# Hybrid mLSTM and S5 layer on 8 cores: five raw slots in the second value half, gate weights in 4 KB pieces, a later opening of the weight ring

## What was changed

The second value half goes through five raw slots instead of three: slots 3 and 4 lie in the first 16 KB of `xt_hi`, over tiles 0 to 3 and 3 to 7, which no unit reads any more at that point. `RAW1_SLOT` gives each unit its slot: unit 26 slot 3, unit 30 slot 4, unit 31 slot 3, units 27, 28 and 29 slots 2, 0 and 1. The loads of 26 and 30 wait for units 22 and 25 to be done (`X_DEAD`), the others for the last unit in their slot.

The gate units are cut another way: unit o i covers 256 rows x all 1024 gate columns, 256 pieces of 4 KB, and the new `gate_unit` multiplies two tiles of the input, each with two column halves that go to banks 0 and 7. Their order becomes o 0, o 1 after v 4, and so on in pairs.

The ring from unit 32 on opens from the end of unit 27 (`unit_done >= 28`) instead of unit 22, with its places in another order; `EARLY_LOADS` is gone, so units 32 to 34 are loaded behind unit 31.

```diff
-RAW3_PLACE = [5, 6, 7, 2, 0, 3, 1, 4, 8]
-RAW3_AFTER = [U_V + 11, U_V + 14, U_V + 17, U_GLU - 2, U_GLU - 1, U_GLU - 1] + [U_GLU] * 4
-EARLY_LOADS = {U_V + 13: U_GLU, U_V + 16: U_GLU + 1, U_V + 19: U_GLU + 2}
+RAW3_PLACE = [2, 0, 7, 1, 6, 3, 5, 4, 8]
+RAW3_AFTER = [U_GLU - 4, U_GLU - 3, U_GLU - 3, U_GLU - 2, U_GLU - 1, U_GLU - 1] + [U_GLU] * 4
+RAW1_SLOT = [n % RAW1 for n in range(U_GLU)]
+RAW1_SLOT[26], RAW1_SLOT[30], RAW1_SLOT[31] = 3, 4, 3
+RAW1_SLOT[27], RAW1_SLOT[28], RAW1_SLOT[29] = 2, 0, 1
+X_DEAD = {26: 23, 30: 26}
...
-            ("v", 4), ("o", 0), ("o", 4), ("v", 5), ("o", 1), ("o", 5), ("v", 6), ("o", 2), ("o", 6),
-            ("v", 7), ("o", 3), ("o", 7)]
+            ("v", 4), ("o", 0), ("o", 1), ("v", 5), ("o", 2), ("o", 3), ("v", 6), ("o", 4), ("o", 5),
+            ("v", 7), ("o", 6), ("o", 7)]
...
-    return n % RAW1 if n < U_GLU else RAW3_SLOT[n]
+    return RAW1_SLOT[n] if n < U_GLU else RAW3_SLOT[n]
...
+    raw1_at = [RING + 8 * KB * place for place in (0, 1, 2, 5, 6)]
+    raw1 = [at(f"raw1_{s}", [P, UNIT], place) for s, place in enumerate(raw1_at)]
...
+                if kind == "o":
+                    return w_in[2 * P * i:2 * P * (i + 1), COL_OG:COL_OG + DA].rearrange("(k p) n -> p k n", p=P), 2
...
-                if RAW1 <= n < U_GLU:
-                    sp.wait_ge(unit_done, n - RAW1 + 1)
+                if n in X_DEAD:
+                    sp.wait_ge(unit_done, X_DEAD[n])
+                elif RAW1 <= n < U_GLU:
+                    before = max(i for i in range(n) if RAW1_SLOT[i] == RAW1_SLOT[n])
+                    sp.wait_ge(unit_done, before + 1)
...
-            for n in range(U_S5 + 6, U_GLU):
-                load(n)
-                if n in EARLY_LOADS:
-                    load(EARLY_LOADS[n])
-            for n in range(U_GLU + len(EARLY_LOADS), U_FFN + 12):
+            for n in range(U_S5 + 6, U_FFN + 12):
                 load(n)
...
+            def gate_unit(n, u):
+
+                w = parts_of(n)
+                for i in range(4):
+                    k, c = divmod(i, 2)
+                    if c == 0:
+                        pe.wait_ge(lo_ready, 2 * n + k + 1)
+                    for wp, rp in PARTS:
+                        m = pe.matmul(psum[0:TO, OWN_BANK[c], :], xt[rp][:, 2 * u + k, T0:T], w[wp][:, 512 * i:512 * (i + 1)],
+                                      start=(u == 0 and k == 0 and wp == 0 and rp == 0),
+                                      stop=(u == 7 and k == 1 and wp == 1))
+                return m
...
-                    if j == 0:
-                        pe.wait_ge(q_evac, 1) if c else after_side(pe, "inputs", 7)
-                    row_unit(n, psum[0:TO, OWN_BANK[c], :], xt, slice(T0, T), 4 * j, j == 0, j == 3).then_inc(unit_done, 1)
+                    if u == 0:
+                        pe.wait_ge(q_evac, 1)
+                        after_side(pe, "inputs", 7)
+                    gate_unit(n, u).then_inc(unit_done, 1)
```

More of the change, by code:

```diff
@@ L170, in raw_use @@
     if n < U_GLU:
-        return n // RAW1 + 1
+        return RAW1_SLOT[:n + 1].count(RAW1_SLOT[n])
     return sum(RAW3_SLOT[i] == RAW3_SLOT[n] for i in range(U_GLU, n + 1))
@@ L222, in build @@
     hid_sq = const("hid_sq", [TO, 4])
-    raw1 = [at(f"raw1_{s}", [P, UNIT], RING + 8 * KB * s) for s in range(RAW1)]
-    lo1 = [at(f"lo1_{s}", [P, UNIT], RING + 8 * KB * s, F32R) for s in range(RAW1)]
+    raw1_at = [RING + 8 * KB * place for place in (0, 1, 2, 5, 6)]
+    raw1 = [at(f"raw1_{s}", [P, UNIT], place) for s, place in enumerate(raw1_at)]
+    lo1 = [at(f"lo1_{s}", [P, UNIT], place, F32R) for s, place in enumerate(raw1_at)]
     hi1 = [at(f"hi1_{s}", [P, UNIT], RING + 8 * KB * (RAW1 + s), F32R) for s in range(HI1)]
@@ L360, in sem @@
             return ctx.enter_context(nc.semaphore(name))
-        raw1_loaded = [sem(f"raw1_loaded{s}") for s in range(RAW1)]
+        raw1_loaded = [sem(f"raw1_loaded{s}") for s in range(RAW1 + 2)]
         raw3_loaded = [sem(f"raw3_loaded{s}") for s in range(RAW3)]
@@ L455, in unit_source @@
                 kind, i = VO_ORDER[n - U_V]
+                if kind == "o":
+                    return w_in[2 * P * i:2 * P * (i + 1), COL_OG:COL_OG + DA].rearrange("(k p) n -> p k n", p=P), 2
                 c, j = divmod(i, 4)
-                return rows_of(w_in, 4 * P * j, {"v": COL_V, "o": COL_OG, "q": 0}[kind] + 512 * c), 4
+                return rows_of(w_in, 4 * P * j, {"v": COL_V, "q": 0}[kind] + 512 * c), 4
             if n < U_OUT:
```

## What the kernel has to compute

```python
hm = rmsnorm(x, p['g_pre_mix'])
proj = hm @ p['w_in']                              # x: 512 prompt rows, 16 rows of each of 8 streams
qk, conv_new = causal_conv(proj[..., :o1], conv_buf, p['w_conv'], p['b_conv'])
v = proj[..., o1:o2]; og = proj[..., o2:o3]; u = proj[..., o5:]
c1, n1, m1, hs = mlstm(q, k, v, li, lf)            # by chunks
ys = s5(u)                                         # diagonal complex state space
out_a = rmsnorm_per_head(hs) * g_mh * sigmoid(og)
z = gelu(ys);  out_b = z * sigmoid(z @ p['w_glu'] + p['b_glu'])
mix = concatenate([out_a, out_b]) @ p['w_out']
x = x + rmsnorm(mix, g_post_mix);  hf = rmsnorm(x, g_pre_ffn)
x = x + rmsnorm((silu(hf @ w_gate) * (hf @ w_up)) @ w_down, g_post_ffn)   # d_ff = 5632
```

## The kernel as it stood

| | us |
|---|---|
| runs of the kernel before | 957.54, 961.2, 1019.75 (median 961.2) |
| the profiled execution, its own time | 963.7 |
| its span, slowest core (core 0) | 961.9 |
| span of the fastest core (core 1) | 941.6 |
| mean granted TensorE clock, core 0 | 0.956 |
| TensorE busy, core 0 | 871.5 |
| VectorE, ScalarE, GpSimd busy, core 0 | 656.2, 506.3, 236.8 |

### Its profile

The page is one execution under the profiler, slowest core; times in us unless marked ns, Lnnn a source line. Parts: engine busy times, 40 slices in busy tenths (PEclk is TensorE's granted clock), DMA queues, the critical chain, the costliest instruction groups (busy, mean ns, idle before and its releaser), DMA issues.

```text
span 961.9 us, 11634 instructions; the slowest of 8 cores (941.6 to 961.9 us)
## 1 busy us (share of the span) xinstructions
PE 871.5 (91%) x4512; PEld 626.4 (65%) x4512; DVE 656.2 (68%) x860; ACT 506.3 (53%) x666; POOL 236.8 (25%) x444
## 2 busy tenths in 40 slices
PE   1599999999979897879899989999999999998987
PEld 1377999889767675557546766566666666655654
DVE  1562487376216977537568588789888888877786
ACT  1542424244223442332686557876777776667664
POOL 0000494117974979880000100000000000000000
PEclk9699999999989998889899989999999999999989
DMA  9974227652252356743789979999999999999992
GB/s 143 178 83 135 45 44 72 61 66 67 48 85 89 87 128 157 175 123 108 299 277 343 315 245 327 337 347 339 326 347 344 331 335 348 339 323 342 341 380 77
DMA packets 56545, 205.80 MB, mean 214 GB/s; under 512 B 16041, under 2 KB 16245, under 8 KB 39642
## 3 DMA queue, kind: packets, MB, share of 16 engines
q1 hardware_dynamic: 55246, 199.84, 71.3%
q0 software_dynamic: 1056, 4.13, 1.8%
q10 hardware_dynamic: 188, 1.09, 0.3%
HBM read 203.23 MB, written 1.82 MB: 213 GB/s over the span
## 4 chain that ended last, share of the span: by engine, by line
PE 70%; DMA 15%; DVE 8%; ACT 4%; issue 1%; SPq 0%; DVEq 0%; ACTq 0%
PE psum L659 36%; PE psum L692 21%; DMA raw<-in_w_in 5%; DMA xrow<-in_x_rows 4%; PE psum L673 4%; DMA raw<-in_w_down 3%; DVE lo L1570 3%; DMA raw<-in_w_up 3%; PE psum L702 2%; ACT hi L1165 2%; DVE ud_lo L1707 1%; PE psum L747 1%; PE psum L738 1%; PE psum L756 1%; DVE ud_hi L1703 1%
## 5 line engine op out<-in xcount | busy, mean ns | idle before, releaser
L1570 DVE TENSOR_TENSOR lo<-raw,hi 128x1024 fp32r<-128x1024 f32 (+1 forms) x384 | 442.2, 1195 | 207.3 <-ACT hi L1165 206.6
L1165 ACT ACTIVATE hi<-raw 128x1024 fp32r<-128x1024 f32 (+1 forms) x384 | 371.1, 1016 | 217.5 <-PE psum L659 102.3
L692 PE MATMUL psum<-hi,xt_hi 128*128 128x512 f32 x320 | 138.3, 432 | 29.9 <-DVE lo L1570 21.0
L659 PE MATMUL psum<-hi,ht_hi 128*80 128x512 f32 x352 | 140.7, 400 | 6.5 <-ACT hid L1540 3.3
L659 PE MATMUL psum<-hi,ht_lo 128*80 128x512 f32 x352 | 139.9, 397 | 0.0
L659 PE MATMUL psum<-lo,ht_hi 128*80 128x512 f32 x352 | 139.7, 397 | 0.0
L692 PE MATMUL psum<-hi,xt_lo 128*128 128x512 f32 x320 | 132.8, 415 | 0.0
L692 PE MATMUL psum<-lo,xt_hi 128*128 128x512 f32 x320 | 131.6, 411 | 0.0
L692 PEld LDWEIGHTS psum<-hi,xt_hi 128*128 128x128 f32 x320 | 79.5, 248 | 42.6 <-DVE lo L1570 16.1
L692 PEld LDWEIGHTS psum<-lo,xt_hi 128*128 128x128 f32 x320 | 79.2, 247 | 9.6
L692 PEld LDWEIGHTS psum<-hi,xt_lo 128*128 128x128 f32 x320 | 79.6, 249 | 8.1
(11 more groups left out here) (394 smaller groups left out, 1095.3 us busy)
## 6 DMA issues: line engine op xcount, KB each, us to landing
raw<-in_w_down SPq DMA_DIRECT2D x44, 1024.0 KB, 28.0
raw<-in_w_in SPq DMA_DIRECT2D x32, 1024.0 KB, 10.8
raw<-in_w_gate SPq DMA_DIRECT2D x32, 1024.0 KB, 16.8
raw<-in_w_up SPq DMA_DIRECT2D x32, 1024.0 KB, 19.3
raw<-in_w_out SPq DMA_DIRECT2D x16, 1024.0 KB, 9.2
raw<-in_w_gate SPq DMA_DIRECT2D x16, 768.0 KB, 25.5
raw<-in_w_up SPq DMA_DIRECT2D x16, 768.0 KB, 25.1
xrow<-in_x_rows SPq DMA_DIRECT2D x4, 1024.0 KB, 32.1
```

Source lines behind the costliest of these rows:

```text
L659: m = pe.matmul(psum[0:TO, banks[c], :], row_tiles[rp][:, tile, :], w[wp][:, 512 * c:512 * (c + 1)], start=(first and wp == 0 and rp == 0) ...
L692: m = pe.matmul(psum[:, V_BANK[t], :], rows(rp, 4 * j + k, t), w[wp][:, 512 * k:512 * (k + 1)], start=(j == 0 and k == 0 and wp == 0 and r ...
L1165: act.activation(hi_of(n)[:, half], raw_of(n)[:, half], ACT.Copy).then_inc(hi_ready, 1)
L1570: dve.tensor_tensor(lo_of(n)[:, half], raw_of(n)[:, half], hi_of(n)[:, half].bitcast(F32), ALU.subtract).then_inc(lo_ready, 1)
```

## Expected

Bound: three-slot ring waits before units 26 and 29, plus half clock. Core 0 gains 3.1 + 1.7 + 4.7 + 2.8 = 12.3 us; the slower new span leaves 11.3, so 961.2 - 11.3 = 949.9, forecast 950 us, range 940 to 962.

## Measured

The kernel now needs 0.99% less time.

The changed kernel took 951.13 us (median of 4 runs, 949.55 to 951.69) against 959.96 for the kernel before beside it: a ratio of 0.9901, 95% interval 0.9886 to 0.9917. In a later comparison it was 0.988 (0.9862 to 0.9899, experiment 10). The forecast was 950 us in a range of 940 to 962.

What follows compares the result with a forecast made beforehand.

Steps and rivals of the forecast that it cites:

- Load of unit 26: Second value half: the earlier load removes the whole 3.14 us TensorE wait before unit 26, with 1.9 us to spare.
- Clock in unit 26: Unit 26's matmuls: the half-clock stretch beside the gap goes, 1.7 us; the one after the "exps" side task stays.
- Load of unit 29: Second value half: the earlier load removes all 4.68 us of TensorE's wait before unit 29, with 0.7 us to spare.
- Clock in unit 29: Unit 29's matmuls: the one half-clock stretch straddling the gap goes with it, worth 2.8 us.
- Rival A: Units 26 and 29: the split is late instead, or feed-forward transfers hold the end; no gain, 961 us; chance 0.14.
- Load of unit 23: Second value half: unit 23's load still waits for unit 20, so its 5.59 us idle time stays.
- Gate units, pieces, ring: Gate units' new order, their 4 KB pieces and the later opened ring: each counted as nothing, 0 us.
- GpSimd "stays near 432": Own states before the S5 outputs: GpSimd's end does not move; its 12 us cover ends only beyond twice the gain.
- Feed-forward: Feed-forward part: takes as long as before, just earlier, since TensorE sets the instant its transfers start.
- Rival C: Feed-forward part: cores drawing at once lower the transfer rate from 340 to 315 GB/s, slower at 970 us; chance 0.06.
- B: Rival: longer pieces also end unit 23's wait and its half-clock stretch, both unit 26 stretches go; 940 us; chance 0.10.
- The sum: Whole kernel: 12.3 us gained on core 0, 10.2 on core 3, 11.3 less in the time, so 950 us.

Runs made afterwards that it cites:

- experiment 10: The changed kernel itself, measured again against the kernel before in a later comparison: ratio 0.988 (0.9862 to 0.9899).
- Experiment 3: The changed kernel, but the load of unit 26 waits for unit 23 as before: ratio 0.9935 to the kernel before.
- Experiment 4: The changed kernel, but the loads of units 29 and 30 wait for unit 26: ratio 0.9979 to the kernel before.
- experiment 5: The kernel before with 14 and 20 filler matmuls in the idle time ahead of units 26 and 29: ratio 0.9955, 4.3 us less.
- experiment 7: The changed kernel, but SP issues nothing behind unit 23's load until it has landed: ratio 0.985 to the kernel before, 947.51 us.
- experiment 1: The changed kernel with five slots but the old gate units (2 KB pieces, old order): ratio 0.9873 to the kernel before, 948.75 us.
- experiment 2: The kernel before, three slots and early ring loads kept, with only the new gate units in 4 KB pieces: ratio 1.0007.
- experiment 6: The kernel before, on three slots, with only the ring opened late (units 32 to 34 loaded behind unit 31): ratio 1.0001.
- Experiment 8: The changed kernel with units reordered to v4 o0 v5 o1 v6 o2 o3 v7 o4 to o7: ratio 0.9819 to the kernel before, 944.04 us.
- experiment 9: Experiment 8's kernel with VectorE splitting unit 24 before its third own step and units 29, 30 between late own steps: ratio 0.983 to the kernel before, 944.37 us.

## Afterwards

### Why the prediction was right or wrong

**Bound.** Right: the ring's three slots made the waits before units 26 and 29. Experiments 3 and 4 bring each of them back by making one unit's load wait as before.

**Load of unit 26** (3.14 us, also the mean of the slower group). Gone, as predicted, but closer than the spare time of 1.9 us. The first half of its split on core 5,

```profile
393.72 1.62 DVE L1591 TENSOR_TENSOR lo<-raw,hi 128x1024 fp32r<-128x1024 f32 x1
```

ended at 395.34, 0.14 us before TensorE wanted it at 395.48; on cores 1, 2 and 6 it was 1.4 to 1.7 us. The prediction counted 1.3 us for a half, and next to each other they took 1.6.

**Clock in unit 26** (1.7 us). 14.60 - 13.29 = 1.3 between cores 0 and 5, and 13.8 - 12.3 = 1.6 in the means of the two slower groups. That the stretch behind "exps" stays held on cores 1 and 5 and not on 2 and 6.

**Load of unit 29** (4.68, 0.7 spare). Gone (5.1 in the mean of the group), with the 0.7 us of spare time that the prediction worked out. Rival A, a late split, was nearer still at unit 26.

**Clock in unit 29** (2.8). 14.11 - 11.37 = 2.7; experiment 5 has 4.3 for both units.

**Load of unit 23, "unchanged, the 5.59 us stay".** This step failed. Over the slower group the wait had been 2.66 to 5.59 us before (3.8 in the mean) and is 5.95 to 7.63 after (6.6). The prediction looked at what releases the load and not at what is in flight with it. It argued that unit 23 is ahead of its followers in the queue, so that they cannot hurt it, and put the 4 KB pieces at nothing. By the table behind experiment 7 its load takes 12.1 to 13.4 us with the early load 26 and the 4 KB pieces together, 10.2 to 11.2 before, 9.0 to 11.8 and 8.2 to 8.5 with one of them. The argument on the core's own queue may even hold, as the transfers slow down before load 26 is issued there; what it left out is that the other cores' loads change as well. How these delay it stays open. The Trainium skill (DMA: Bandwidth & Descriptors, Two DMAs through the same engine are not ordered) says that descriptors of one queue start in order but are pipelined. The landings of loads 23 and 24 agree, 2.6 us apart though each took over 13 us on core 5 (issued at 355.7 and 358.5, landed at 369.1 and 371.7). The longer wait took back 2.8 us of the gain, and the 48 matmuls of unit 23 took 0.7 us longer at half clock (13.15 to 13.8 in the mean).

**Gate units, pieces, ring** (0). Right by the time in experiments 1, 2 and 6. Inside, the pieces are not nothing: with five slots the wait before unit 23 is 4.4 us without them and 6.6 with them (6.9 in experiment 10), by one profile each. In the time this doesn't show, as the interval of experiment 1 (0.9852 to 0.9895) touches those of the change.

**GpSimd "stays near 432", with 12 us of cover.** Missed in size. 432 is core 0's; on its group it was 432.2 to 434.4 before and is 435.3 to 435.9 after. Its first own step, core 0 before and core 5 after, and its last copy after:

```profile
347.04 0.87 POOL L519 TENSOR_TENSOR own_tmp<-lam,sst 128x180 f32<-128x180 f32 x1 [3.31 <-ACT su_b L1290]
```

```profile
346.05 0.77 POOL L527 TENSOR_TENSOR own_tmp<-lam,sst 128x180 f32<-128x180 f32 x1 [4.88 <-ACT su_b L1311]
...
435.10 0.20 POOL L2237 COPY fin<-su_b 128x12 f32<-128x12 f32 x1
```

So its unchanged own steps take 89.3 us instead of 85.2 (89.1 to 89.4 on the slower group, 85.2 to 86.6 before). The S5 outputs began at 444.47, and the cover is 9 us. Experiment 8 used it up with a half of 88 to 90 us, some 17 below before and 7 below the change, not at twice the gain.

**Feed-forward.** Right: 398.4 to 399.2 us before, 396 to 398 after, from its first matmul to the end of the span, at 338 GB/s. Rival C did not come; nor did B, since the wait that it needed gone grew.

**The sum.** In the means of the slower group: 3.1 + 5.1 for the two waits, 1.6 + 2.7 for their clock, less 2.8 + 0.7 at unit 23, and 0.7 from shorter waits before units 22 and 25, make 9.7; the half got 10.1 shorter. The medians are 8.8 us apart (11.5 in experiment 10). The prediction had 11.3, which is outside the interval of the first comparison (8.0 to 10.9 us) and inside that of the second. That the time came out only 1.1 us away, at 951.1, is partly luck: the gain was 2.5 us smaller than forecast, and the kernel before beside it ran 1.2 us faster than the 961.2 that it was taken from.

### What to carry to other kernels

Price an earlier load twice: by the idle time that it ends, and by what it does to the loads in flight with it, those of the other cores too. An extra slot lets loads start in a bunch, and the one awaited first can pay for it; a wait on SP until it has landed gave 0.3 to 0.5% here (0.988 and 0.990 to 0.985). A gap in TensorE costs its length and the half-clock stretch beside it, so filler matmuls show what the clock share is. Cover of another engine is not a constant: GpSimd's own steps grew from 86 to 89 to 90 us as the path beside them got denser. And before a wait is taken away, look how far the next engine is from being the bound: in experiment 9 it was there already.

### What the runs showed of the hardware

The same 1 MB load landed 7.9 to 14.0 us after its issue at the same point of the program, and 13.3 to 18.1 us after it when five were issued within 11 us. While it was slow, the core's DMA engines were busy (share 1.02) at 88 GB/s. The loads of unit 25 in 4 KB pieces took 5.5 to 6.2 us on the faster cores of the change, those in 2 KB pieces 8.1 to 9.9 in experiment 1.

The half clock comes without any idle time too, behind the narrow "exps" matmuls (0.50 at 409.0 to 412.4 before, 0.59 at 405.5 to 409 after), but not on every core: the same matmuls left it at 1.00 on cores 2 and 6 after the change and on core 3 before.

GpSimd's unchanged own steps took 85.2 to 88.0 us before, 88.4 to 90.6 after the change and 89.5 to 91.0 in experiments 8 and 9, over all cores. That it shares something with VectorE is only inferred.

And the cores split in two groups of four, already 8 us apart when unit 20 begins, with other members from run to run (0, 3, 4, 7 before; 1, 2, 5, 6 after), one of each pair 0-1, 2-3, 4-5 and 6-7. The four slower cores of these two traces start within 0.3 us of one another, and the others 1.6 to 13.7 ms later, as far as the times of different cores can be compared. All of them run one program on the same weights; what decides who is late was not found.
